# Turning the halo's attention weights with VectorE blocks and GpSimd copies instead of TensorE transposes and ACT copies

### Which function is being tuned?

```python
def stick_breaking_attention(q, k, v):
    z = einsum("bhqd,bhkd->bhqk", q, k) * scale
    mask = s_pos < t_pos
    log_keep = where(mask, log_sigmoid(-z), 0.0)
    log_stick = cumsum(log_keep, axis=3, reverse=True) - log_keep
    a = where(mask, exp(log_sigmoid(z) + log_stick), 0.0)
    return einsum("bhqk,bhkd->bhqd", a, v)
```

### What does the change do?

The seven transposes on TensorE and the seven copies of ACT for the halo are gone. VectorE turns all of `take`'s 896 halo columns in 32x32 blocks with one instruction, into the free row of `take`. Within each block the keys are then on 32 partitions and the 4 used rows in the first 4 columns. Four partition groups (head pairs) times four blocks of each 128 keys have to be carried to the partitions that `aT` wants: sixteen GpSimd copies, each of which waits for the one ahead of it. AV0 and the load of `val_raw` wait for the last of them.

```diff
+HALO_PLACED = 1 + PAIRS * (P // HROWS)
...
-            sp.wait_ge(s["tr_ready"], 2 * (HEADS + 1))
+            sp.wait_ge(s["tr_ready"], 2 * HEADS)
+            sp.wait_ge(s["halo_placed"], HALO_PLACED)
             load_val(1)
...
             pool.wait_ge(s["ln_squared"], 2)
             tt(var2[:], ln_sq[:, 0, :], ln_sq[:, 1, :], ALU.add).then_inc(s["ln_folded"], 1)
+
+            pool.wait_ge(s["ln_folded"], 2)
+            pool.wait_ge(s["stick_done"], HEADS + 2)
+            turned = take[:, 1, 0:HKEYS].rearrange("p (t b r) -> p t b r", b=P // HROWS, r=HROWS)
+            for p in range(PAIRS):
+                for b in range(P // HROWS):
+                    pool.wait_ge(s["halo_placed"], 1 + p * (P // HROWS) + b)
+                    rows = turned[HROWS * p:HROWS * (p + 1), :, b, 0:2 * HALO].rearrange("p t (a c) -> p a t c", c=HALO)
+                    nc.gpsimd.tensor_copy(aT[HROWS * b:HROWS * (b + 1), 2 * p:2 * p + 2, 0:TT - 1, 0:HALO],
+                                          rows).then_inc(s["halo_placed"], 1)
...
-                    pe.wait_ge(s["tr_read"], 2 * (HEADS + 1))
-                    pe.wait_ge(s["at_zero"], 1)
+                    pe.wait_ge(s["tr_read"], 2 * HEADS)
+                    pe.wait_ge(s["halo_placed"], HALO_PLACED)
...
-            values(7, lambda: transposes(HEADS))
+            values(7)
...
-                    tiles = range(4 * h, min(4 * h + 4, HKEYS // P))
-                    for t in tiles:
-                        rows = src[:, t % 4, :].rearrange("p (k r) -> p k r", r=HROWS)[:, :, 0:2 * HALO]
-                        ins = A(aT[:, :, t, 0:HALO].rearrange("p (k a) c -> p k a c", a=2),
-                                rows.rearrange("p k (a c) -> p k a c", c=HALO), ACT.Copy)
-                    ins.then_inc(s["tr_read"], 1)
...
-            transposed_out(8)
...
             stick(HEADS)
+            dve.wait_ge(s["stick_done"], HEADS + 1)
+            dve.wait_ge(s["tr_ready"], 2 * (HEADS - 2))
+            nc.vector.transpose(take[:, 1, 0:HKEYS], take[:, 0, 0:HKEYS]).then_inc(s["stick_done"], 1)
             dve.wait_ge(side_read["LN_VAR"], 1)
```

More of the change, by code:

```diff
@@ L222, in build @@
             squared var_ready root_ready rstd_ready ones_rounded diag_ready row_ready row_read ones_set own_scaled own_ready own_read sig_done u_done halo_set conv_ready
-            pool_mean job_ready z_ready z_read stick_done tr_ready tr_read at_zero
+            pool_mean job_ready z_ready z_read stick_done tr_ready tr_read halo_placed
             ln_centred ln_folded ln_squared ln_scaled ln_affine swish_done
@@ L552, in _ @@
             pool.wait_ge(s["z_ready"], HEADS)
-            nc.gpsimd.memset(aT[:, :, TT - 1, 0:HALO], 0.0).then_inc(s["at_zero"], 1)
+            nc.gpsimd.memset(aT[:, :, TT - 1, 0:HALO], 0.0).then_inc(s["halo_placed"], 1)
             pool.wait_ge(s["ln_squared"], 2)
             tt(var2[:], ln_sq[:, 0, :], ln_sq[:, 1, :], ALU.add).then_inc(s["ln_folded"], 1)
+            pool.wait_ge(s["ln_folded"], 2)
[7 more added lines that the diff above has]
+                                          rows).then_inc(s["halo_placed"], 1)
             for b in range(KT // 2):
@@ L696, in transposes @@
                         pe.wait_ge(s["tr_read"], n - 1)
-                    tiles = range(4 * h, 4 * h + 4) if u < HEADS else range(4 * h, min(4 * h + 4, HKEYS // P))
-                    for t in tiles:
+                    for t in range(4 * h, 4 * h + 4):
                         ins = nc.tensor.transpose(bank[6 + h][:, (t % 4) * P:(t % 4 + 1) * P],
@@ L975, in transposed_out @@
                     src = bank[6 + h].rearrange("p (t n) -> p t n", n=P)
-                    if u < HEADS:
-                        A(aT[:, u, 4 * h:4 * h + 4, HALO:], src, ACT.Copy).then_inc(s["tr_read"], 1)
-                        continue
-                    tiles = range(4 * h, min(4 * h + 4, HKEYS // P))
-                    for t in tiles:
-                        rows = src[:, t % 4, :].rearrange("p (k r) -> p k r", r=HROWS)[:, :, 0:2 * HALO]
-                        ins = A(aT[:, :, t, 0:HALO].rearrange("p (k a) c -> p k a c", a=2),
-                                rows.rearrange("p k (a c) -> p k a c", c=HALO), ACT.Copy)
-                    ins.then_inc(s["tr_read"], 1)
+                    A(aT[:, u, 4 * h:4 * h + 4, HALO:], src, ACT.Copy).then_inc(s["tr_read"], 1)
             def mix_out(name, k, **affine):
```

### What did one profiled run look like?

One profiled execution on the slowest core, in us unless ns is written; L12 is line 12 of the kernel. 1 busy time (PEld: TensorE's weight loads), 2 busy tenths in 40 slices (PEclk: granted clock), 3 DMA queues, 4 the chain that ended last, 5 costly groups with the idle time before them and its releaser, 6 DMA issues.

```text
span 267.6 us, 4217 instructions; the slowest of 8 cores (266.7 to 267.6 us)
## 1 busy us (share of the span) xinstructions
PE 260.2 (97%) x1662; PEld 227.3 (85%) x1662; DVE 184.4 (69%) x318; ACT 141.4 (53%) x224; POOL 31.3 (12%) x46
## 2 busy tenths in 40 slices
PE   8899999999999999999999999999999999999991
PEld 8788888899977877878889999889889988999980
DVE  1766434696799999985200559497886896878863
ACT  3766374835015657738720753492664357545733
POOL 1104400547080000030000030000000000000000
PEclk9999999999999999999999999999999999999997
DMA  5999999979411424209999599918999999994002
GB/s 123 314 250 258 297 290 323 337 237 320 127 48 38 152 78 154 83 6 271 283 336 320 206 309 311 300 32 239 317 312 334 317 324 335 338 309 158 0 0 78
DMA packets 19043, 59.29 MB, mean 222 GB/s; under 512 B 2000, under 2 KB 4432, under 8 KB 18384
## 3 DMA queue, kind: packets, MB, share of 16 engines
q1 hardware_dynamic: 18736, 58.75, 70.7%
q10 hardware_dynamic: 288, 0.27, 0.3%
HBM read 58.49 MB, written 0.52 MB: 221 GB/s over the span
## 4 chain that ended last, share of the span: by engine, by line
PE 95%; DMA 2%; ACT 1%; issue 0%; DVE 0%; SPq 0%; DVEq 0%; ACTq 0%
PE psum L571 39%; PE psum L577 16%; PE psum L809 15%; PE psum L641 7%; PE psum L778 6%; PE psum L699 3%; PE psum L738 3%; PE psum L673 2%; DMA x_raw<-in_xT 2%; PE psum L838 1%; PE psum L685 1%; PE psum L720 0%; PE psum L609 0%; PE psum L874 0%; PE psum L676 0%
## 5 line engine op out<-in xcount | busy, mean ns | idle before, releaser
L1297 DVE TENSOR_TENSOR val_lo<-val_raw,val_hi 128x1024 fp32r<-128x1024 f32 (+1 forms) x24 | 26.0, 1132 | 25.7 <-ACT val_hi L1062 25.7
L809 PE MATMUL psum<-x1g,gate_w 128*128 128x130 f32 x352 | 41.3, 276 | 0.0
L809 PEld LDWEIGHTS psum<-x1g,gate_w 128*128 128x128 f32 x352 | 40.6, 191 | 0.4
L571 PE MATMUL psum<-w_hi,x_hi 128*128 128x512 f32 x64 | 26.2, 409 | 0.0
L577 PE MATMUL psum<-x_hi,w_hi 128*128 128x512 f32 x64 | 24.6, 392 | 0.7 <-ACT x_hi L913 0.7
L571 PE MATMUL psum<-w_hi,x_lo 128*128 128x512 f32 x64 | 25.1, 392 | 0.0
L571 PE MATMUL psum<-w_lo,x_hi 128*128 128x512 f32 x64 | 25.0, 390 | 0.0
L577 PE MATMUL psum<-x_lo,w_hi 128*128 128x512 f32 x64 | 25.0, 390 | 0.0
L577 PE MATMUL psum<-x_hi,w_lo 128*128 128x512 f32 x64 | 24.9, 390 | 0.0
L1062 ACT ACTIVATE val_hi<-val_raw 128x1024 fp32r<-128x1024 f32 (+1 forms) x24 | 21.6, 976 | 0.0
L1271 DVE TENSOR_TENSOR_SCAN keep<-keep 128x1024 f32<-128x1024 f32 (+1 forms) x9 | 20.3, 2254 | 0.2 <-ACT keep L970 0.2
(11 more groups left out here) (176 smaller groups left out, 510.3 us busy)
## 6 DMA issues: line engine op xcount, KB each, us to landing
gate_w<-in_gate_w SPq DMA_DIRECT2D x22, 512.0 KB, 10.6
val_raw<-in_val_w SPq DMA_DIRECT2D x5, 2048.0 KB, 14.3
own_w<-in_own_w SPq DMA_DIRECT2D x10, 512.0 KB, 15.6
down_raw_a<-in_down_w SPq DMA_DIRECT2D x10, 512.0 KB, 6.6
down_raw_b<-in_down_w SPq DMA_DIRECT2D x10, 512.0 KB, 8.1
x_raw<-in_xT SPq DMA_DIRECT2D x16, 256.0 KB, 7.5
wk_raw<-in_wk SPq DMA_DIRECT2D x8, 256.0 KB, 8.0
xn_a<-in_xn SPq DMA_DIRECT2D x4, 512.0 KB, 8.3
```

Source lines behind the costliest of these rows:

```text
L571: ins = mm(dst, lhs[a], rhs[b], start=(first and n == 0), stop=(last and n == 2), **check)
L809: ins = mm(bank[4 + m % 2][:, i * 256:i * 256 + EXT], gate_w[:, (f + i) % TT, k, :], x1g[:, k, :], start=(k == 0 and i == 0), stop=(k == K ...
L1297: tt(val_lo[:, k, 0:n], val_raw[:, g % 2, k, 0:n], val_hi[:, k, 0:n].bitcast(F32), ALU.subtract).then_inc(s["val_low"], 1)
```

### How fast was the old version?

| | before |
|---|---|
| time of three runs, us | 270.08, 270.65, 270.74 (median 270.65) |
| span of the profiled execution, us | 267.6 (cores 266.7 to 267.6; its own time as a run is not in the record) |
| TensorE busy | 260.2 us, 97% of the span |
| VectorE, ACT, GpSimd busy | 69%, 53%, 12% |
| share of TensorE in the chain of waits | 95% |
| the halo's seven ACT copies | 0.64 us, from 131.34 |
| mean granted TensorE clock, median of each die | 0.994 and 0.996 of full speed |

### What did the forecast say?

The prediction took TensorE's gapless chain of waits through V7 and AV0 to bound the kernel. Taking 0.76 us of transposes from 270.65 us, with the added work off the chain, gave 269.9 us, range 269.3 to 271.3.

### Did it help?

The kernel needs nearly the same time, 0.39% less.

The changed kernel took 269.37 us (median of 12 runs, 268.78 to 269.88), the kernel before 270.43 us in the runs beside it (12 runs, 269.75 to 271.36). The ratio is 0.9961, with a 95% interval of 0.9951 to 0.9972: 1.06 us less, between 0.76 and 1.33. The profiled execution was the one of 268.85 us, with a span of 267.0 us on its slowest core, 5.

What follows compares the result with a forecast made beforehand.

Steps and rivals of the forecast that it cites:

- The chain on TensorE bounds the stage, and what is taken out of it returns in full.: From V7 almost to the end TensorE bounds the kernel; removing 0.76 us of transposes should return in full.
- ACT's seven copies pay nothing by themselves.: ACT waits for TensorE before and behind its seven halo copies, so removing them alone gains nothing.
- VectorE's transpose ends at 126.2 to 127.1 and makes nothing late.: The added 128x896 transpose follows the halo's multiply, takes between 1.09 and 2.02 us; VectorE is then idle until 128.87.
- Sixteen GpSimd copies at 0.2 to 0.28 us each, ended by 131.6.: Sixteen serial GpSimd copies behind VectorE's transpose take 3.2 to 4.5 us in all, ending at 129.4 to 131.6.
- The rival, 0.62 us each: GpSimd's copies end near 137.0, delaying AV0; kernel about 273.4 us. Slower by over 0.3% had chance 0.16.
- AV0 wants them at least 1.9 us later.: GpSimd's last copy ends at least 1.9 us before AV0, which could start at about 133.55.
- The sum, 270.65 - 0.76 = 269.9 us, within 0.3% the likeliest.: Whole kernel 0.28% faster; chances: faster by over 0.3% 0.38, within 0.3% 0.46, slower by over 0.3% 0.16.

### Why was the prediction right, and what it left open?

The main cause: the seven TensorE transposes for the halo, 0.76 us in the middle of the values job V7, stood on a chain of TensorE work without a gap, and the change took them out of it. With the transposes alone put back, unread, and all else as changed, the kernel took 0.9994 (0.9982 to 1.0006) of the time before; the changed kernel took 0.9963 (0.9950 to 0.9975) beside it. From V7's start to that of the next job, AV0, it went from 6.28 to 5.49 us. The mean span of the eight cores fell from 267.51 to 266.74 us with the change and stood at 267.55 us with the transposes put back.

- *The chain on TensorE bounds the stage, and what is taken out of it returns in full.* Right. From V7's start to the last VectorE operation of the kernel it took 135.43 to 135.48 us before and 134.64 to 134.69 after, on every core. It holds upwards too: with 28 unread transposes it took 137.76 to 137.81 us, 3.1 us more than in the changed kernel and as much as V7 got longer. No wait further down swallowed any of it. The load of `val_raw`, which the change sends out 1 us earlier, had no part in it: with each GpSimd copy made twice it went out 4.3 us later than in the changed kernel, and the way from AV0 on grew by at most 0.12 us.
- *ACT's seven copies pay nothing by themselves.* Borne out as far as it could be seen. With the transposes back and the copies still away, the way from V7's start to the last VectorE operation was 135.44 to 135.48 us on the eight cores, as before. With the copies back and the transposes away, ACT still had 1.01 us of idle time before it could read V7. That kernel only ran at a granted clock of 0.90 to 0.95, so its whole time can't be compared.
- *VectorE's transpose ends at 126.2 to 127.1 and makes nothing late.* Right: 1.11 us, ended at 126.26, and the reciprocal behind it still waited 2.65 us for ACT. "VectorE: DVE Perf Modes" of the Trainium skill, section "The three transpose paths", says that VectorE turns 32x32 blocks only, while TensorE or a DMA turns a full 128x128. This kernel agrees, as its one transpose needs sixteen GpSimd copies to bring the blocks to their partitions. It is the copies, not the turning, that make up most of the new path: 4.17 us of the 5.41 us from the start of the turning to the last copy.
- *Sixteen GpSimd copies at 0.2 to 0.28 us each, ended by 131.6.* Right: 0.26 us each with its wait, 4.17 us in all, ended at 130.56. The small copy of 64x8 at 188 ns was the fitting row; these of 32x28 took 203 ns. The rival, 0.62 us each, did not come.
- *AV0 wants them at least 1.9 us later.* Right: the last copy ended 3.0 us ahead of AV0. With each copy made twice, AV0 began 1.56 us after the end of V7 and the kernel took 1.7 us more, so the copies can end up to 2.8 us later before they cost anything. I had counted 3.0 for that; the start of TensorE 0.20 us behind the last copy was missing.
- *The sum, 270.65 - 0.76 = 269.9 us, within 0.3% the likeliest.* The path and the size of the step on it were right: the chain lost 0.79 us, 0.76 us of transposes and 0.03 us around them. The whole time fell by more, 1.06 us (0.76 to 1.33) or 0.39% (0.28% to 0.49%). So the outcome lies above 0.3% by its middle value, which the prediction held slightly less likely, and the interval doesn't decide between the two. The time of 269.37 us lies in the range, but near its lower end of 269.3, and partly by luck: the kernel before had a median of 270.43 us beside it, 0.22 us under the 270.65 us that the sum starts from. The other 0.2 to 0.3 us have no term in the sum. They don't lie in the work of the cores, whose mean span fell by 0.77 us (by 0.74 us in the first measurement), so nothing shows that the kernel ahead of V7 gained too. They lie outside the spans: a run took 2.03 to 2.11 us longer than its slowest core's span in the kernel before, and 1.77 to 1.81 us longer in the changed kernel and in every variant of it, the one with the transposes put back too. What makes this difference stays open.

### What carries over to other kernels?

Where the chain of waits lies on one engine without a gap nearly to the end, as it did here, the smallest work on that engine is worth its full time, and work on the others is free as long as it ends before its deadline. So it paid to trade 0.76 us of TensorE for 5.3 us of VectorE and GpSimd with 2.8 us to spare. Price the long side path by a row of the same kind and size, include the wait between its links (some 60 ns here, fifteen times) and the 0.2 us until the waiting engine starts, and compare its end with the deadline. When a gain is of the size of the scatter of whole runs, read it from a fixed mark to a fixed mark on every core: the gains on the eight cores agreed within 0.1 us, where the times of single runs spread by 1.1 us. And set the time of a run beside the spans of its cores: a part of the gain that stands in no span, 0.2 to 0.3 us here, isn't explained by the chain.

### What did the runs show of the hardware?

- GpSimd's copies across partition groups, 32x28 elements in four-dimensional patterns, took 203 ns, against 188 ns for the plain small copy of 64x8. No plain copy of 32x28 was measured, so what the pattern alone costs isn't known. Crossing the groups costs nothing that shows: four of the sixteen copies stay in their own group of 32 partitions and twelve cross, and all took 200 to 208 ns. With each copy made twice, the longest of the 32 took 305 ns. An addition of 128x130 took 412 ns.
- A VectorE transpose in 32x32 blocks over 128x896 f32 took 1.11 us, against 1.09 us for a multiply and 2.02 us for a scan of that width.
- Inside a run of matmuls, seven TensorE transposes of 128x128 f32 stood for 0.77 us of the chain and 28 for 3.06 us, 109 to 110 ns each. An instruction's own record lasts 272 ns, so the sum of seven such records would have said 1.9 us.
